# Reordering VectorE's and ScalarE's work in the scan rows of a state-space block

## The diff under test

It makes three moves inside the rows of the scan. VectorE does the evacuation (and, from row 14, the sum of squares) ahead of the chunk's elementwise work (`turned`) instead of behind it. The split of a weight unit into `wlo`, which rows 8 to 17 did in two halves over two rows, is done whole at the even row. ScalarE computes the decays of chunk 0 in row 6 ahead of that row's silu instead of behind it.

```diff
--- before.py
+++ after.py
@@ -824,6 +824,9 @@
                         act.wait_ge(cs_stored, 16 * NC)
                         load_sums(0)
                         load_sums(1)
+                    if r == TOK_AT + 4:
+                        act.wait_ge(tokh_ready, i + 1)
+                        decays(0)
                     if r in SCAN_AT:
                         gg, c = SCAN_AT[r]
                         n, w = gg * NC + c, CHUNKS[c][1]
@@ -835,9 +838,6 @@
                     if 0 < r <= 12:
                         act.wait_ge(xbc_new, i * 12 + r)
                         nc.scalar.activation(conv_out(r - 1), conv_out(r - 1), ACT.Silu).then_inc(xs_ready, 1)
-                        if r == TOK_AT + 4:
-                            act.wait_ge(tokh_ready, i + 1)
-                            decays(0)
                     elif 12 < r <= 20:
                         q = r - 13
                         z = stg[:, q % 2, SSD_TAPS - 1:]
@@ -1990,8 +1990,6 @@
                     nc.vector.scalar_tensor_tensor(YNlo[:, q, :], Y[:, q, :], gain_vec(q), YNhi[:, q, :].bitcast(F32), ALU.mult, ALU.subtract).then_inc(yn_ready, 1)
                 for r in range(21):
-                    if r in SCAN_AT:
-                        turned(*SCAN_AT[r])
                     if r:
                         evacuate(r - 1)
                     if r == TOK_AT + 1:
@@ -2002,6 +2000,8 @@
                         add_square(r - 14)
                     if r == 18:
                         group_variance(0)
+                    if r in SCAN_AT:
+                        turned(*SCAN_AT[r])
                     if 0 < r <= 12:
                         convolve(r - 1)
                     if r in SCAN_AT:
@@ -2012,9 +2012,7 @@
                         group_root(0)
                     for q in range(*((0, 7) if r == 19 else (7, 8) if r == 20 else (0, 0))):
                         low_part(q)
-                    if 8 <= r < 18:
-                        split_low("half", r // 2 - 1, i * 14, r % 2)
-                    elif r and r % 2 == 0:
+                    if r and r % 2 == 0:
                         split_low("half", r // 2 - 1, i * 14)
                 add_square(7)
                 group_variance(1)
```

## What the kernel has to compute

```python
z, xbc, dt_raw, q, k, v, g_ssd, g_att = split_cols(u @ w_in, IN_WIDTHS)
xbc = silu(causal_dwconv(xbc, conv_w, conv_b))
...
# ssd_chunked: cs = cumsum(dt * a) inside a chunk
xdt = xc * dtc[..., None]
lmat = exp(where(causal, cs_t[..., :, None] - cs_t[..., None, :], -inf))
cb = einsum('bclgn,bcsgn->bcgls', cc, bc)
y_diag = einsum('bcgls,bcgrls,bcsgrp->bclgrp', cb, lmat, xdt)
states = einsum('bclgn,bclgr,bclgrp->bcgrpn', bc, exp(cs[:, :, -1:] - cs), xdt)
# step over the chunks: h = exp(cs[-1]) * h + state
y_off = einsum("bclgn,bcgrpn,bclgr->bclgrp", cc, prev, exp(cs))
...
# gated_group_rmsnorm
g = y * silu(z)
y = g * rsqrt(mean(g * g over a group) + EPS) * w
```

## The kernel as it stood

| what | value |
|---|---|
| median of 3 runs | 2579.81 us (2579.33 to 2579.84) |
| the profiled execution's own time | 2579.81 us |
| its span, first to last instruction | 2578.0 us |
| TensorE matmul busy | 2447.7 us, 95% |
| VectorE busy | 1556.3 us, 60% |
| ScalarE busy | 875.4 us, 34% |
| mean granted TensorE clock | 0.977 |

### Its profile

The page is one execution under the profiler, slowest core; times in us unless marked ns, Lnnn a source line. Parts: engine busy times, 40 slices in busy tenths (PEclk is TensorE's granted clock), DMA queues, the critical chain, the costliest instruction groups (busy, mean ns, idle before and its releaser), DMA issues.

```text
span 2578.0 us, 39899 instructions
## 1 busy us (share of the span) xinstructions
PE 2447.7 (95%) x15333; PEld 2175.2 (84%) x15333; DVE 1556.3 (60%) x2803; ACT 875.4 (34%) x1343; POOL 61.6 (2%) x55
## 2 busy tenths in 40 slices
PE   7998999999989899999999989989998999999998
PEld 4886888878779888888888889988997999999997
DVE  5554444346468665444457876876665655883784
ACT  3122122233335433222243772574332333222222
POOL 0000000000011100000000000000100000000000
PEclk9999999999989899999999999999999999999999
DMA  4236222344352102222222432342221122223222
GB/s 145 87 103 128 98 92 87 110 151 126 107 151 50 46 17 83 97 98 98 84 95 93 115 91 84 100 101 80 86 77 64 63 82 83 96 84 131 82 89 107
DMA packets 91773, 242.48 MB, mean 94 GB/s; under 512 B 24886, under 2 KB 58166, under 8 KB 67638
## 3 DMA queue, kind: packets, MB, share of 16 engines
q1 hardware_dynamic: 29056, 198.26, 22.1%
q10 hardware_dynamic: 60808, 36.42, 6.5%
q0 software_dynamic: 1760, 5.77, 1.0%
HBM read 230.51 MB, written 11.14 MB: 94 GB/s over the span
## 4 chain that ended last, share of the span: by engine, by line
PE 84%; DVE 7%; issue 4%; ACT 3%; ACTq 1%; DMA 1%; DVEq 0%
PE ps L958 40%; PE ps L1190 28%; PE ps L1291 3%; PE ps L1144 3%; DVE wlo L1451 2%; PE ps L1089 1%; PE ps L1127 1%; PE ps L1376 1%; PE ps L1048 1%; ACTq L616 1%; PE ps L1350 1%; DMA buckets<-in_buckets 1%; ACT whi L516 1%; PE ps L975 1%; PE ps L1116 1%
## 5 line engine op out<-in xcount | busy, mean ns | idle before, releaser
L516 ACT ACTIVATE whi<-raw 128x2048 fp32r<-128x2048 f32 x187 | 357.7, 1913 | 752.2 <-PE ps L958 510.2
L1190 PE MATMUL ps<-parts,whi 128*128 128x264 f32 x2752 | 482.6, 292 | 24.9 <-DVE wlo L1451 14.4
L1451 DVE TENSOR_TENSOR wlo<-raw,whi 128x2048 fp32r<-128x2048 f32 (+1 forms) x207 | 431.5, 2085 | 68.1 <-ACT whi L516 67.3
L958 PE MATMUL ps<-parts,whi 128*128 128x512 f32 x1360 | 432.4, 399 | 4.8 <-DVE parts L1668 4.8
L1190 PEld LDWEIGHTS ps<-parts,whi 128*128 128x128 f32 x2752 | 390.5, 190 | 37.8 <-issue 33.7
L958 PEld LDWEIGHTS ps<-parts,whi 128*128 128x128 f32 x1360 | 257.4, 190 | 68.1 <-issue 7.2
L958 PE MATMUL ps<-parts,wlo 128*128 128x512 f32 x680 | 270.3, 398 | 0.0
L1190 PE MATMUL ps<-parts,wlo 128*128 128x264 f32 x1200 | 245.2, 286 | 0.0
L958 PE MATMUL ps<-Mhi,whi 128*128 128x512 f32 x512 | 203.6, 398 | 4.7 <-DVE Mlo L1542 4.7
L958 PE MATMUL ps<-Mhi,wlo 128*128 128x512 f32 x512 | 203.6, 398 | 0.0
L958 PE MATMUL ps<-Mlo,whi 128*128 128x512 f32 x512 | 203.5, 398 | 0.0
(11 more groups left out here) (361 smaller groups left out, 3858.0 us busy)
## 6 DMA issues: line engine op xcount, KB each, us to landing
raw<-in_stream SPq DMA_DIRECT2D x187, 1024.0 KB, 4.8
bands<-scratch ACTq DMA_DIRECT2D x8, 1024.0 KB
csb<-sums_d ACTq DMA_DIRECT2D x16, 512.0 KB, 5.6
near<-bands ACTq DMA_DIRECT2D x20, 256.0 KB, 2.7
csf<-sums_d ACTq DMA_DIRECT2D x32, 128.0 KB, 6.0
Qst<-parts POOLq DMA_DIRECT2D x14, 256.0 KB, 6.1
tabs<-bands ACTq DMA_DIRECT2D x8, 418.0 KB, 4.2
X<-in_x SPq DMA_DIRECT2D x4, 512.0 KB, 16.0
```

What stands on the lines that cost most here:

```text
L516: nc.scalar.activation(whi[:, s, :], raw[:, s, :], ACT.Copy).then_inc(hi_done, 1)
L958: mm = nc.tensor.matmul(out, w[:, s, at], x(k), start=k + j == 0, stop=k == k_tiles - 1 and j == 2)
L1190: mm = nc.tensor.matmul(ps[:, 2 * par + h, 0:HALF], w[:, s, at], x[:, k, h * HALF:(h + 1) * HALF], start=k + j == 0, stop=k == k_tiles - 1 ...
L1451: low = nc.vector.tensor_tensor(wlo[:, s, a:b], raw[:, s, a:b], whi[:, s, a:b].bitcast(F32), ALU.subtract)
```

## Timing with the edit

Change in run time: +0.64%.

The kernel after takes 2597.35 us (median of 5 runs, 2590.88 to 2601.53) against 2579.81 us before (median of 5 runs too, 2577.56 to 2585.25). The ratio is 1.0064, with a 95% interval of 1.0049 to 1.008, and the medians differ by 17.5 us. In a second measurement it took 2598.54 us against 2579.07 us, a ratio of 1.0078 (1.0062 to 1.0093).

A forecast was written before the change was run, and what follows sets the result against it. The prediction took TensorE to bound the stage, held back by waits for VectorE's L and wlo. About 3 us lost per pass, near 6 us over both, on 2579.8 us gave 2585.5 us, range 2578 to 2591 us.

The forecast's parts named there:

- the sum: Scan rows, two passes: wlo waits won against later L, about 3 us lost per pass, near 6 us over both.
- the wait for `wlo` goes: Scan rows: TensorE's 7.2 us of first-pass waits for wlo vanish, 3.13 us before row 14; up to 14.4 us won.
- L comes later, and by how much: Rows 14 to 17: row 14 gains 0.9 us; L comes 2.5, 1.4 and 4.6 us later in rows 15, 16, 17.
- About 2.3 us more before L: Odd scan rows on VectorE: whole split, evacuation and sum of squares ahead of L, about 2.3 us more, overlapping starts deducted.
- Row 17 had no slack: Row 17: its scan matmuls start without a wait before the change, so a later L delays them.
- rows 9 and 11 eat the wait won at row 12: Rows 9 and 11 lose 0.5 and 1.2 us, using up the 1.7 us wait won at row 12.
- what row 17's delay is worth at the end: L 4.6 us later in row 17; row 18 drops a 0.6 us wlo wait and a half split; about 3 us lost per pass.
- The strongest case for the other side: Scan rows: VectorE's idle time absorbs the longer sequence, wlo waits vanish unpaid, near 2565.4 us; chance of over 0.2% faster 0.13.

## Afterwards

### Why the prediction was wrong

The forecast was 2585.5 us, with 2578 to 2591 us as its range; measured were 2597.35 us. The direction was right and the size was not: a loss of 5.7 us was forecast, and it was 17.5 us.

**The main cause of the measured time.** Two delays add up, and each brings a lower TensorE clock with it. First, the decays of chunk 0 were put ahead of a silu on ScalarE that TensorE needs next. Row 7's transposes wait 3.6 us for it in the first pass and 3.1 us in the second. With this move alone the kernel takes 2590.56 us against 2576.41 us, a ratio of 1.005 (1.0036 to 1.0065). Second, VectorE makes L, the masked decays that the scan matmuls read, and L now stands behind the evacuation, the sum of squares and, in odd rows, a whole weight split. TensorE waits for L in rows 9, 11, 14, 15 and 17, 10.1 us in the first pass and 10.4 us in the second. With VectorE's two moves alone the kernel takes 2587.39 us against 2576.41 us, a ratio of 1.004 (1.0025 to 1.0056). Together they cost 17.5 us, and 19.5 us in a second measurement. In the trace the scan's stretch grew by 10.5 and 9.0 us in its two passes while TensorE's waits in it grew by 4.1 and 5.3 us; the rest is work at the lower clock behind the waits.

**The ScalarE move had no term in the sum, and that was the step that failed.** The prediction priced VectorE's two moves and put the third one, ScalarE's, at nothing without a reason. Alone it costs 14.2 us by the medians. The 5.7 us that were forecast belong to VectorE's moves, which alone cost 11.0 us. It could have been priced from the trace of before: there the silu began 0.55 us before the decays (1418.47 and 1419.02), and TensorE began row 7's transposes at 1420.36 without waiting. What came ahead of the silu is eight ReLUs (1.68 us), a table load (1.28 us), an exp (0.31 us), 0.55 us without work, and one more table load (1.28 us). In the kernel after that is 5.15 us from the first ReLU to the silu, of which slack took part and 3.6 us reached TensorE. In the whole kernel the move adds four table loads (70 against 66), two a pass, since the exp now stands between two silus. The Trainium skill, "ScalarE: Activation LUTs", section "What ACT_TABLE_LOAD costs", gives 1283 ns for the load itself, and the trace agrees with 1.28 us. It gives about 2.66 us for a whole switch with the drain; here the exp ended at 1419.98 and the silu's load had ended by 1421.81, 1.83 us later, so the measurement is the shorter one.

**Right: the wait for `wlo` goes.** The prediction took 7.2 us a pass as removed. After the change TensorE waits for no `wlo` in the scan rows.

**Right: L comes later, and by how much.** "About 2.3 us more before L" in odd rows was forecast; from the gate's product to L it is 5.13 us in row 15 against 2.84 us, 2.29 us more. Counted from row 13's transposes, the scan matmuls of rows 14 to 17 moved by -1.3, +2.0, +1.9 and +4.8 us, where -0.9, +2.5, +1.4 and +4.6 us had been said. Row 17 had no slack, as the prediction said: before the change L ended at 1524.45 and the scan matmuls began at 1524.50. The sum for row 17: 1532.67 - 1524.50 = 8.17 us, less the 3.38 us by which row 13 was already late. For rows 16 and 17 the agreement is partly luck: 1.7 us of their delay is the lower clock behind row 15's wait (7.46 us against 5.80 us from its scan matmuls to row 16's transposes), which the prediction didn't have.

**Right in direction: rows 9 and 11 eat the wait won at row 12.** They wait 1.13 and 1.24 us for L. They eat only a part: rows 8 to 12 come out 1.3 us shorter (46.86 us against 48.13 us), where no gain was forecast. TensorE's waits for the chunk's state (Hs), which the prediction left out, fell from 1.8 to 0.5 us there.

**Mis-sized: what row 17's delay is worth at the end.** From +4.6 us at row 17 the prediction came down to 3 us a pass, since it took off a wait at row 18 and half a split. With VectorE's moves alone the first pass is 7.0 us longer (165.90 us against 158.94 us) and the second 5.8 us. That execution was the slowest of six; by the medians the kernel lost 11.0 us, where 6 us were forecast. From row 17's transposes to the sum of squares it takes 13.28 us against 8.74 us: 3.0 us of that is the wait for L and 1.6 us the lower clock behind it. Behind it nothing comes back: the `wlo` wait of 0.6 us at row 18 is gone, but the wait at the group norm's spread grew from 2.0 to 2.7 us.

**Left out: the clock.** The prediction has no term for it. The mean granted clock of the passes fell from 0.99 and 0.97 to 0.94 in both. Of the 19.5 us by which the passes grew, waits are 9.4 us, so about half is work at the lower clock. In the first pass that costs 2.5 us in row 7 (11.06 us instead of 8.57 us, no further wait in it), 1.7 us behind the wait of row 15 and 1.6 us behind that of row 17, 5.7 us of 10.5 us. In row 14 it costs nothing: the row took 13.38 us with a low stretch and 11.73 us without one in two executions of the same kernel, the wait for L that follows was 2.71 and 4.36 us, and row 15's scan matmuls began at the same point, 28.51 us after row 13's transposes. VectorE and ScalarE set that moment. A low stretch doesn't follow every such wait: in the second pass of the same execution row 7 took 8.55 us after a wait of 3.1 us. Filling TensorE's waits with unused matmuls raised the clock from 0.93 to 0.95 and 0.96 and took 4.1 us back by the medians, 2598.54 to 2594.46 us, with intervals that overlap. The 4.1 us are not the clock's whole share, as low stretches were left in the filled kernel. The trace shows one place where filling worked: behind row 17's wait the clock was 1.00 instead of 0.74, and the work took 4.93 us instead of 6.49 us. Behind row 15's wait most of the loss was left (7.42 us, against 7.46 and 8.00 us unfilled and 5.80 us before the change). The Trainium skill, "TensorE: Matmul & The Clock Gate", section "HAM oscillation — how this bites in real kernels", says that waits for DMA between groups of matmuls send the clock back to its lower level. This trace agrees, with waits for VectorE: the groups of eight matmuls behind the waits of rows 15 and 17 take 1.97 and 1.80 us against 1.16 us.

**The strongest case for the other side** was that VectorE would have the idle time, so that the `wlo` waits would go unpaid. It fell: waits for L went from 1.1 to 10.1 us in the first pass as the 7.2 us of waits for `wlo` went away.

**Open.** Which of VectorE's two moves costs more is not settled. With the ScalarE move in place, the reordering took the time from 2590.56 to 2595.99 us and the whole split took it from 2590.56 to 2591.61 us, but the intervals overlap. Open too is what the kernel would take with the clock up throughout, and why the same wait is followed by a low stretch in one pass and not in the other.

### What to carry to other kernels

Price every move of a change, the small one on an engine at 34% busy too: what matters is whether a busy engine's next instruction stands behind it, and whether it brings table loads with it, as the exp between two silus did here with two of 1.28 us. On an engine that works in order, look at where moved work falls relative to the engine's own wait: in row 15 VectorE stood idle for 1.88 us until the silu of z came, and did the 2.28 us split behind that wait, ahead of L. Whether the split would pay ahead of the wait was not tried. Where the critical engine waits longer than before, look at its clock behind the waits as well, and add it to the price: here it was 5.7 us of the first pass's 10.5 us. Then ask whether another engine's chain hides it.

### What was not expected of the hardware

A wait of 3.5 to 3.6 us ahead of row 7 in the first pass was followed in every kernel without filler that had it by a row of 11.06 to 11.14 us instead of 8.57 us. In the second pass a wait of 3.0 to 3.2 us was followed by anything from 8.55 to 11.37 us. So TensorE's clock can fall behind a wait of a few microseconds and cost 1.6 to 2.8 us on top, and whether it does can't be told from the wait's length. The low stretches vary from one execution to the next, and so does the time: with nothing changed, the kernel before ran from 2570.98 us (granted clock 0.979) to 2584.13 us (0.975) in one set of 12 runs.
